# High and low part of turned rows side by side per feature tile, and evictions ahead of the next unit's scores

**Profile.** The page is one execution under the profiler, slowest core; times in us unless marked ns, Lnnn a source line. Parts: engine busy times, 40 slices in busy tenths (PEclk is TensorE's granted clock), DMA queues, the critical chain, the costliest instruction groups (busy, mean ns, idle before and its releaser), DMA issues.

```text
span 3289.1 us, 42814 instructions
## 1 busy us (share of the span) xinstructions
PE 3262.1 (99%) x16478; PEld 2757.9 (84%) x16478; DVE 1998.2 (61%) x2497; ACT 1618.4 (49%) x2264; POOL 181.5 (6%) x194
## 2 busy tenths in 40 slices
PE   9999999999999999999999999999999999999999
PEld 7888888888888888888978888888888878888887
DVE  6466555555554545555555677756766657764775
ACT  6555544444443444344444465545555746554553
POOL 0022200010000000000000200000010010000000
PEclk9999999999999999999999999999999999999999
DMA  7845666666666666665656566666656546666665
GB/s 249 242 131 154 171 182 193 193 185 200 187 191 189 190 190 188 192 186 174 198 159 190 163 191 190 191 189 186 189 180 194 165 138 190 189 191 192 186 186 159
DMA packets 323927, 608.89 MB, mean 185 GB/s; under 512 B 19468, under 2 KB 46424, under 8 KB 323120
## 3 DMA queue, kind: packets, MB, share of 16 engines
q1 hardware_dynamic: 320256, 594.05, 60.6%
q0 software_dynamic: 3504, 12.52, 1.4%
HBM read 603.22 MB, written 3.28 MB: 184 GB/s over the span
## 4 chain that ended last, share of the span: by engine, by line
PE 96%; DVE 2%; ACT 1%; DMA 1%; issue 0%; POOL 0%; SPq 0%; DVEq 0%; ACTq 0%
PE ps L347 21%; PE ps L315 18%; PE ps L317 18%; PE ps L316 18%; PE ps L348 11%; PE ps L333 2%; PE ps L335 1%; PE ps L334 1%; PE ps L513 1%; DVE w_lo L301 1%; PE ps L537 1%; PE ps L410 1%; DMA raw<-w_in 1%; PE ps L502 0%; ACT w_hi L290 0%; PE ps L539 0%
## 5 line engine op out<-in xcount | busy, mean ns | idle before, releaser
L301 DVE TENSOR_TENSOR w_lo<-raw,w_hi 128x1024 fp32r<-128x1024 f32 (+3 forms) x1138 | 1370.0, 1239 | 619.3 <-ACT w_hi L290 602.0
L290 ACT ACTIVATE w_hi<-raw 128x1024 fp32r<-128x1024 f32 (+3 forms) x1138 | 1149.4, 1042 | 721.0 <-DMA raw<-w_mlp_out 143.8
L347 PE MATMUL ps<-l_both,w_hi 128*128 128x512 f32 x2944 | 1033.8, 397 | 0.6 <-issue 0.6
L348 PE MATMUL ps<-l_both,w_lo 128*128 128x256 f32 x2944 | 823.5, 280 | 0.0
L347 PEld LDWEIGHTS ps<-l_both,w_hi 128*128 128x128 f32 x2944 | 552.6, 188 | 134.3 <-issue 1.0
L315 PE MATMUL ps<-w_hi,m_hi 128*128 128x512 f32 (+1 forms) x1476 | 572.9, 388 | 2.9 <-ACT main L1428 2.9
L317 PE MATMUL ps<-w_hi,m_lo 128*128 128x512 f32 (+1 forms) x1476 | 570.0, 386 | 0.0
L316 PE MATMUL ps<-w_lo,m_hi 128*128 128x512 f32 (+1 forms) x1476 | 569.9, 386 | 0.0
L348 PEld LDWEIGHTS ps<-l_both,w_lo 128*128 128x128 f32 x2944 | 555.1, 189 | 0.3
L315 PE MATMUL ps<-w_hi,l_both 128*128 128x512 f32 (+3 forms) x1260 | 483.5, 384 | 4.2 <-DVE w_lo L301 3.4
L317 PE MATMUL ps<-w_hi,l_both 128*128 128x512 f32 (+3 forms) x1260 | 476.4, 378 | 0.0
(11 more groups left out here) (360 smaller groups left out, 2234.7 us busy)
## 6 DMA issues: line engine op xcount, KB each, us to landing
raw<-ffn_up SPq DMA_DIRECT2D x256, 512.0 KB, 3.7
raw<-w_in SPq DMA_DIRECT2D x176, 512.0 KB, 3.9
raw<-w_mlp_in SPq DMA_DIRECT2D x128, 512.0 KB, 3.7
raw<-w_mlp_out SPq DMA_DIRECT2D x128, 512.0 KB, 3.9
raw<-ffn_down SPq DMA_DIRECT2D x128, 512.0 KB, 4.6
raw<-ab_w_in SPq DMA_DIRECT2D x64, 512.0 KB, 3.6
raw<-w_branch SPq DMA_DIRECT2D x48, 512.0 KB, 3.9
raw<-cd_w_in SPq DMA_DIRECT2D x40, 512.0 KB, 3.7
```

The lines of the kernel that those rows point to most:

```text
L290: nc.scalar.activation(w_hi[:, k % RING, 0:n], raw[:, k % RING, 0:n], ACT.Copy).then_inc(hi_done, 1)
L301: nc.vector.tensor_tensor(w_lo[:, k % RING, 0:n], raw[:, k % RING, 0:n], w_hi[:, k % RING, 0:n].bitcast(F32), ALU.subtract).then_inc(lo_do ...
L347: nc.tensor.matmul(o, hi[:, j, cols], l_both[:, :, kt, :], start=first and j == 0, stop=False)
L348: m = nc.tensor.matmul(o[:, 0, :], lo[:, j, cols], lh[0][:, kt, :], start=False, stop=last and j == len(kts) - 1)
```

**Starting point.**

- time, median of 3: 3291.16 us (3289.32 to 3294.15)
- the profiled execution, its span: 3290.91 us, 3289.1 us
- TensorE busy, granted clock: 3262.1 us (99%), 0.999
- VectorE, ScalarE busy: 1998.2 us (61%), 1618.4 us (49%)
- chain that ended last: TensorE, VectorE, ScalarE, DMA: 96%, 2%, 1%, 1%
- L347, L348 (turned pair) in that chain: 21%, 11%
- DMA: 185 GB/s in the mean

**Reference program.**

```python
def first_block(x, ...):
    for layer in range(DEPTH):
        h = rms_norm(x, norm_mix[layer])
        ... = jnp.split(h @ w_in[layer], SPLIT_POINTS, axis=-1)      # three attentions and a merge gate
        y = jnp.einsum('bsmc,mcd->bsmd', branches, w_branch[layer])
        x = x + jnp.sum(gate * y, axis=2) @ w_out[layer]
        h = rms_norm(x, norm_mlp[layer])
        x = x + jnp.square(jax.nn.relu(h @ w_mlp_in[layer])) @ w_mlp_out[layer]
    return rms_norm(x, norm_final)

def second_block(x, ...):
    for layer in range(2):
        h = rms_norm_2(x, mix_pre_g[layer])
        m = mixer_ab(h, ...) if layer % 2 == 0 else mixer_cd(h, ...)  # attention and a second branch, @ w_out
        x = x + rms_norm_2(m, mix_post_g[layer])
        h = rms_norm_2(x, ffn_pre_g[layer])
        x = x + rms_norm_2(channel_mixer(h, ffn_up[layer], ...), ffn_post_g[layer])
    return x
```

**Patch.**

`l_both` is laid out per feature tile, high part and low part of one tile side by side, so that the 512 columns of a turned product are one run; the views of the high and the low part follow. In `dve_attend` a second hook, `ahead`, runs before the scores of the next unit are scaled; the evictions of the blocks that ended (`branch_block`, and the copies in `mixer_out`) move into it, while the weight splits stay where they were. In the second mixer of the second block, ScalarE's eviction 8 moves ahead of one turned block, and the splits around it shift by one on ScalarE and VectorE.

```diff
--- before.py
+++ after.py
@@ -132,8 +132,8 @@
         l_rows, m_rows = [g.__enter__() for g in rows_guard]
         for g in reversed(rows_guard):
             g.__exit__(None, None, None)
-        l_both = sb("l_both", [P, 2, KT, TOK], F32R)
-        lh = (l_both[:, 0], l_both[:, 1])
+        l_both = sb("l_both", [P, KT, 2 * TOK], F32R)
+        lh = (l_both[:, :, 0:TOK], l_both[:, :, TOK:2 * TOK])
         mh = (sb("m_hi", [P, KT, TOK], F32R), sb("m_lo", [P, KT, TOK], F32R))
         raw_guard = nc.sbuf_tensor("raw", [P, RING, CHUNK], F32)
         raw = raw_guard.__enter__()
@@ -342,10 +342,10 @@
             lo = w_lo[:, k % RING, :].rearrange("p (a b) -> p a b", b=BW)
             for j, kt in enumerate(kts):
                 for t, bk in enumerate(banks):
-                    o = ps[:, bk, :].rearrange("p (a b) -> p a b", a=2)
+                    o = ps[:, bk, :]
                     cols = slice(P * t, P * (t + 1))
-                    nc.tensor.matmul(o, hi[:, j, cols], l_both[:, :, kt, :], start=first and j == 0, stop=False)
-                    m = nc.tensor.matmul(o[:, 0, :], lo[:, j, cols], lh[0][:, kt, :], start=False, stop=last and j == len(kts) - 1)
+                    nc.tensor.matmul(o, hi[:, j, cols], l_both[:, kt, :], start=first and j == 0, stop=False)
+                    m = nc.tensor.matmul(o[:, 0:TOK], lo[:, j, cols], lh[0][:, kt, :], start=False, stop=last and j == len(kts) - 1)
             m.then_inc(chunk_used, 1)
 
         def turned_block(pe, q, u, banks, k0=0, need=None, hook=None):
@@ -573,7 +573,7 @@
                     act.wait_ge(at_pv, n0 + j + 1)
                     nc.scalar.activation(u.out[0], ps[:, bank(T, "bo", g), 0:TOK], ACT.Copy).then_inc(at_ohi, 1)
 
-        def dve_attend(dve, us, n0, g0, T, chain, between=None):
+        def dve_attend(dve, us, n0, g0, T, chain, between=None, ahead=None):
             ends = [j for j, u in enumerate(us) if u.last]
             for i in range(len(us) + out_lag(T)):
                 j = i - 2
@@ -591,6 +591,8 @@
                         chain(m)
                         m = nc.vector.tensor_tensor(rec, rec, u.gate, ALU.mult)
                     m.then_inc(at_r, 1)
+                if ahead is not None:
+                    ahead(i)
                 j = i - 1
                 if 0 <= j < len(us):
                     u, n = us[j], n0 + j
@@ -1813,13 +1815,12 @@
             nc.scalar.activation(mul, mul, ACT.Sqrt, scale=-1.0).then_inc(lru_a, 1)
             splits(53, 57)
             turned(T_CD + 5, qrT)
-            splits(57, 58)
+            splits(57, 59)
+            evict(8, 56, lambda tt: zx[:, tt, 0:BW])
             turned(T_CD + 6, gy[0], ACT.Gelu_apprx_tanh)
-            splits(58, 59)
+            splits(59, 60)
             act.wait_ge(lru_v, 4)
             nc.scalar.activation(mh[0][:, 8:12, :], xc[:, 0:4, :], ACT.Copy).then_inc(lru_a, 1)
-            splits(59, 60)
-            evict(8, 56, lambda tt: zx[:, tt, 0:BW])
             for n in range(4):
                 splits(60 + n, 61 + n)
                 evict(9 + n, 57 + n, lambda tt: zkv[:, tt, BW * n:BW * (n + 1)], "rkv", row0=R_CD if n == 3 else None)
@@ -1948,14 +1949,16 @@
                 else:
                     nc.vector.tensor_tensor(mix[n], mix[n], acc(1), ALU.mult).then_inc(acc_free, 1)
 
-            def merge_amid(i):
+            def merge_ended(i):
                 done, before = amid(AMID_C, i - 1), amid(AMID_C, i - 2) if i > 0 else 0
                 for n in range(2):
                     if before < 12 * n + 12 <= done:
                         branch_block(n)
+
+            def merge_amid(i):
                 split_lo(dve, Q_M, range(SPLIT if i == 0 else split_to(AMID_C, i - 1), split_to(AMID_C, i)))
 
-            dve_attend(dve, uc, N_C, G_C, TA, chain, merge_amid)
+            dve_attend(dve, uc, N_C, G_C, TA, chain, merge_amid, merge_ended)
             split_lo(dve, Q_M, range(split_to(AMID_C, len(uc) + 3), 36))
             for n in (2, 3):
                 split_lo(dve, Q_M, range(36 if n == 2 else 12 * n + 6, 12 * n + 16))
@@ -2245,7 +2248,7 @@
                 nc.vector.reciprocal(ST["rstd"], ST["root"]).then_inc(norm_v, 1)
 
             def mixer_out(q, o, u, r, us, n, g, parts):
-                def out_amid(i):
+                def out_ended(i):
 
                     done = amid(AMID_OUT, i - 1)
                     if i > 0 and done % 4 == 0 and done > amid(AMID_OUT, i - 2):
@@ -2258,9 +2261,12 @@
                         else:
                             dve.wait_ge(chunk_used, 8 * q + o + done)
                             nc.vector.tensor_copy(to, acc(0)).then_inc(acc_free, 1)
+
+                def out_amid(i):
                     split_lo(dve, q, range(o + (SPLIT if i == 0 else split_to(AMID_OUT, i - 1)), o + split_to(AMID_OUT, i)))
 
-                dve_attend(dve, us, n, g, TD, chain, out_amid)
+                dve_attend(dve, us, n, g, TD, chain, out_amid, out_ended)
+                out_ended(HEADS + 4)
                 out_amid(HEADS + 4)
                 at = split_to(AMID_OUT, HEADS + 4)
                 for b, end in enumerate(OUT_ENDS[:3]):
@@ -2449,12 +2455,13 @@
                 if n == 5:
                     taken(T_CD + 5)
             chain(i)
+            splits(58, 59)
             taken(T_CD + 6)
             nc.vector.tensor_tensor(xc[:, 0:4, :], xc[:, 0:4, :], gy[0], ALU.mult).then_inc(lru_v, 1)
-            splits(58, 59)
+            splits(59, 60)
             dve.wait_ge(lru_a, 8)
             nc.vector.tensor_tensor(mh[1][:, 8:12, :], xc[:, 0:4, :], mh[0][:, 8:12, :].bitcast(F32), ALU.subtract).then_inc(lru_v, 1)
-            splits(59, 62)
+            splits(60, 62)
             dve.wait_ge(thi_done, T_CD + 8)
             dve.sem_inc(lhs_ready, 1)
             nc.vector.tensor_tensor(xc[:, 4:8, :], xc[:, 4:8, :], gy[1], ALU.mult).then_inc(lru_v, 1)
```

**Predicted.** The prediction took TensorE, busy 99% of the span, to bound the kernel. From 3291.2 us it took 20.6 us for the layout and 3 us for the moved evictions: 3267.6, rounded to 3268 us, range 3252 to 3289.

**After the run.** About level: a run takes 0.27% less time than it did.

The changed kernel takes 3281.7 us (median of 8 runs, 3280.6 to 3285.9) against 3291.2 us before: the ratio is 0.9973, 95% interval 0.9964 to 0.9981. It is faster by 9.5 us, where 23 us were forecast.

The account below looks back on a forecast made before the run.

Parts of the forecast that it names:

- What bounds the kernel: Whole kernel: TensorE, busy 99% of the span at full granted clock; only shorter slots or removed waits move the end.
- 20.6 us for the layout: Turned products: one run of 512 columns instead of two of 256 saves 7 ns a pair, over 2944 pairs.
- VectorE's evictions ahead of the next unit's scores: Four first-row evictions and two branch products moved ahead: most of TensorE's 3.3 us and about 1 us waits go, some 3 us.
- The softmax, which the prediction had 1.4 us later: Units' softmax after the moved evictions: starts 1.4 us later, two steps of about 5 us before TensorE needs it.
- the way to a slower kernel: Break costs nothing, pairs stay at 353 ns, six later softmaxes each hold TensorE 1.4 us: 3299 us; chance of slower 0.05.
- The moved ScalarE eviction changes no wait that I see: ScalarE's moved eviction: no visible wait changes, and no term for it in the forecast sum.

**Why the prediction was wrong.**

The change gave 9.5 us, and 23 us were forecast. The cause of the measured outcome is the order of the evictions, not the layout: five evictions by VectorE and one by ScalarE no longer hold TensorE back as long, 5.5 and 2.7 us of the 10.3 us between the two profiled executions. With the VectorE evictions moved alone the kernel took 3285.4 us against 3291.4 us. With ScalarE's moved alone it took 3289.0 us, which the times alone can't tell from nothing (ratio 0.9996, 0.9986 to 1.0005), but its place in the trace is 2.7 us shorter. With the layout alone it took 3292.0 us, ratio 1.0003 (0.9994 to 1.0012).

- **What bounds the kernel** was right: TensorE is busy 99% of the span, and only its slots and waits count.
- **The failed step: 20.6 us for the layout**, by which each turned pair would get 7 ns shorter once its 512 columns are one run. A turned pair is a matmul of 512 columns, high and low part of 256 tokens, and one of 256 columns. The prediction took 353 ns a turned pair from one stretch of eleven pairs, built a pair of 347 ns out of slots measured elsewhere, and read the difference as the price of the break between two runs of 256 columns, with 2944 pairs to multiply it by. The term measured 0. The sum of the slots was right, and so was the 353 ns, but both are levels of the same two matmuls: in the kernel before, with two runs, 1040 pairs in three long stretches took 347 ns and 1792 pairs in five took 353 ns. The trace of the kernel before has the lower level ahead of 1000 us and at 2000 us, and this alone shows that the break can't be the cause. With eight runs of 64 columns in place of one, the kernel took 3283.6 us, and the same two levels came.
- Two sentences of the Trainium skill bear on this. Its page SBUF — State Buffer, the note on cachelines under "Door 1: The DMA port swizzle", says that consecutive accesses to the same 16-byte line, four fp32 values, are at full bandwidth, and that an access which crosses to a new line pays a penalty. Runs of 256 or of 64 fp32 values touch no more lines than one run does, so by this the breaks should cost nothing; the runs agree. The Trainium skill's page PSUM — Partial Sum Buffer, "Specifications (TRN2)", says that any non-contiguous access pattern slows matmuls significantly. The product written in eight runs of 64 fp32 values doesn't show it, at 347 and 353 ns a pair as with one run, and here the measurement decides.
- **VectorE's evictions ahead of the next unit's scores: 3 us forecast, 5.5 us in the trace, 6.0 us (2.0 to 8.2) by the times with these evictions moved alone.** The mechanism was right: TensorE's four waits for a copy and one for a branch product are gone. The softmax, which the prediction had 1.4 us later, is no later: VectorE had idled 1.12 us for the scores just there, and the copies fill that time. So the way to a slower kernel, by six softmaxes that hold TensorE, didn't come (its sum is 3299.6, not 3299). The size was taken from the idle time that the wait list shows, 0.8 to 0.9 us for each place and not all of it; from start to start each of the five places gained 1.0 to 1.2 us. The idle time begins only at the modelled end of the matmul before. Of the two branch products one had such a wait, the other none.
- **"The moved ScalarE eviction changes no wait that I see"** was wrong: TensorE's wait list had 2.9 us, its longest single one, for an eviction by ScalarE. On TensorE's timeline it lies at 2614.55 us, behind this very eviction, whose place the diff moves. ScalarE had stood 3.07 us idle for a transposition before it, and took it only after two splits and a copy. The move gave 2.7 us in the trace, and not all of it is the wait: behind it, from 2614.5 to 2618 us, TensorE had run at a granted clock of 0.52, with 512 columns in 0.43 us instead of 0.23, and lost 1.7 us by that. The wait itself was 3.1 us from start to start, and 2.0 us come back in two later ones. The same half clock lies behind that wait in the two other kernels that have it (the layout alone, VectorE's evictions alone), and isn't there in the three in which the eviction is moved. That the wait brings the half clock about is argued from these six traces, one for each kernel.
- **The rest** is a stretch of 256 turned pairs from 1202 us, 1.6 us in the profiled executions, and 0.4 us at the first matmuls. The stretch was at 353 ns in the kernel before and with the layout alone, at 347 ns in the changed kernel, with eight runs, and with either order moved alone, which both have the old layout and one of which has nothing changed ahead of it. So it isn't a work of the layout or of the order there. How much of it is in the medians isn't known, as only one execution of each kernel has a trace; the two orders alone, 6.0 and 2.4 us, make 8.4 of the 9.5 us, but either may hold a part of that stretch.

**What to carry to other kernels.**

Before a slot's length is put down to an operand's form, look whether the same instruction has the same length in all its stretches; a difference of 2% inside one kernel is as large as the one to be explained, and a count of 2944 turns a wrong 7 ns into 20 us. On an engine that is busy 99%, list all its waits, however few, and look for the one that each moved instruction ends. An eviction belongs where the evicting engine would idle for something else; the gain is to be read from start to start, as it isn't the listed idle time: here it was larger, by what the modelled end hides and by matmuls at half clock behind the wait, and smaller by waits that came up later. Read the granted clock of the stretch behind a long wait too.

**What the runs showed of the hardware.**

- The same pair of matmuls with weights of 128 columns (512, then 256 columns of fp32r) settles at 346.7 or at 353.3 ns, for 240 to 512 pairs on end, at a granted clock of 1.00 in either. The level is there within the first 16 pairs of a stretch. What sets it stays open; it wasn't tried. In the kernel before, 1792 pairs at the upper level hold 12 us.
- One slot, with weights of 128 columns, is 227 ns for 512 columns and 120 ns for 256: 13 to 14 ns over the columns at the upper clock level of 2.4 GHz (213 and 107 ns), for either length. The Trainium skill, TensorE: Matmul & The Clock Gate, "Wait — 56ns, not 53.3ns?", gives about 2.5 ns over them for matmuls back to back. Here, with fp32r and new weights for each matmul, it is 13 to 14 ns, and the measurement decides.
- Behind a wait of 2.9 us (3.3 us from start to start) TensorE's granted clock was 0.52 in the next 3.5 us, in all three traces that have the wait; behind the one of 1.0 us that replaces it, for the next eviction, it stayed at 1.00, in all three that have that one. 512 columns took 427 ns a slot at the half clock and 227 ns at the full one; the stretch cost 1.7 us. The half clock also came once without a listed wait, at 124.8 us in the kernel with eight runs, behind 16 matmuls of 32 columns and two of 384 columns on 32 rows; the five other traces have the same matmuls there, at 1.00.
- The times of one and the same kernel before ran from 3287.0 to 3295.7 us in 33 runs, about as wide as the whole gain. A part of this goes with the granted clock: the 11 runs with a mean of 0.998 took 3292.7 us in the mean, the 20 with 0.999 took 3290.7. Changes of 2 to 3 us were settled by the starts in the trace, not by the medians.
